# A ring of six weight slots, six chunks beside each norm, and modulation by dot products, in a two-layer hybrid block on one core

## The diff under test

There are now six slots of raw weights and high parts, and the remainder is written over the raw chunk. Chunk n + 6 is fetched when chunk n is through. The first six chunks of each input projection and of each feed-forward stage run tile by tile of the norm, in six PSUM banks (all but the last two tiles, which run chunk by chunk). In layer 0 these six chunks come from a second copy in eight slabs, one a tile, beside the rows of the two first modulation vectors. A modulation vector is now one VectorE multiply with a running sum for each feature tile, against a broadcast copy of silu(c); four tiles of the first shift are summed on TensorE. The other sums are spread one or two to a chunk. The gates, decays and scans of the recurrence are placed after the six chunks, and the loops of the feed-forward are written out.

```diff
+GRP = 6
+SLOTS_W = 6
+PE_SHIFT = 4
+IN_GRP_BANKS = [0, 1, 2, 3, 4, 5]
+UP_GRP_BANKS = [0, 1, 2, 3, 4, 6]
...
-        raw = sb("raw", [P, 2, KT * P])
-        wH = sb("wH", [P, 2, KT * P], fp32r)
-        wL = sb("wL", [P, 2, KT * P], fp32r)
+        raw = sb("raw", [P, SLOTS_W * KT * P])
+        wL = at("wL", [P, SLOTS_W * KT * P], raw_at, fp32r)
+        wH = sb("wH", [P, SLOTS_W * KT * P], fp32r)
...
 # SyncE
-            for s in range(4):
-                sp.dma_start(adaw[:, s, :], A["ada"][s]).then_inc(ada_in[s], 16)
+            for kt in range(KT):
+                sp.dma_start(stage[:, 2 * kt, :], A["ada"][KT + kt]).then_inc(stage_in[2 * kt], 16)
+                sp.dma_start(stage[:, 2 * kt + 1, :], A["ada"][kt]).then_inc(stage_in[2 * kt + 1], 16)
+                sp.dma_start(slab_of(raw, kt), A["w0"][kt]).then_inc(slab_in[kt], 16)
...
+                else:
+                    sp.wait_ge(chunk_done, n - SLOTS_W + 1)
+                sp.dma_start(chunk_of(raw, n), A["w"][n]).then_inc(w_in[slot(n)], 16)
...
 # VectorE
-                    ins = STT(out=macc[:, :], in0=adaw[:, slot, :], scalar=csil[:, kt:kt + 1], in1=macc[:, :],
-                              op0=ALU.mult, op1=ALU.add)
+            def dot_unit(tile, seg, kt):
+                STT(out=tile, in0=tile, scalar=1.0, in1=csb[:, :], op0=ALU.mult, op1=ALU.mult,
+                    accum_out=mod[:, seg, kt:kt + 1]).then_inc(ada_used, 1)
...
+            for kt in range(KT):
+                dve.wait_ge(stage_in[2 * kt], 16)
+                dot_unit(stage[:, 2 * kt, :], 1, kt)
+                if kt >= PE_SHIFT:
+                    dve.wait_ge(stage_in[2 * kt + 1], 16)
+                    dot_unit(stage[:, 2 * kt + 1, :], 0, kt)
...
+                STT(out=rt(kt), in0=xt(kt), scalar=fcol, in1=bank(6), op0=ALU.mult, op1=ALU.mult).then_inc(tmp_ready, 1)
+                dve.wait_ge(slab_hi, kt + 1)
+                TT(slab_of(wL, kt), slab_of(raw, kt), slab_of(wH, kt).bitcast(fp32), ALU.subtract).then_inc(slab_lo, 1)
...
-                    lo_chunk(n + 2, n % 2)
+                    if i > 1 or (i == 1 and l > 0):
+                        lo_chunk(n + SLOTS_W - 1)
...
-                    if LT < i <= 2 * LT:
+                    if GRP < i <= GRP + LT:
...
-                    if i == 2 * LT + 2:
+                    if i == FIRST_G + 1:
...
 # TensorE
-            def mod_sum(seg, norms):
...
-                for j in range(KT):
-                    last = nc.tensor.transpose(bank(6, 2)[:, j * P:(j + 1) * P], macc[:, j * P:(j + 1) * P],
-                                               ident[:, :])
-                last.then_inc(mod_cols, 1)
...
+            def group_products(n0, banks, k0, between=None):
+                slabs = n0 == 0
+                for kt in range(KT - 2):
+                    if slabs:
+                        pe.wait_ge(slab_lo, kt + 1)
+                    pe.wait_ge(hi_ready, k0 + kt + 1)
+                    for c, b in enumerate(banks):
+                        if kt == 0 and not slabs:
+                            pe.wait_ge(w_lo, w_no(n0 + c))
+                        mm(bank(b), block_of(wH, n0 + c, kt), hH[:, kt, :], kt == 0, False)
+                        mm(bank(b), block_of(wL, n0 + c, kt), hH[:, kt, :], False, False)
+                    if between:
+                        between(kt)
+                    pe.wait_ge(*lo_part(k0, kt))
+                    for c, b in enumerate(banks):
+                        last = mm(bank(b), block_of(wH, n0 + c, kt), hL[:, kt, :], False, False)
...
+                group_products(B, IN_GRP_BANKS, k0, shifts_between)
+                for i in range(GRP, NPROJ):
+                    if i >= GRP + 2:
                         pe.wait_ge(*proj_release(l, i - 2))
-                    tile_products(bank(i % 2), n % 2, hH, hL, ready)
-                    if 1 <= i <= LT:
-                        gates(i - 1)
+                    tile_products(bank(in_bank(i)), B + i, hH, hL)
+                    if i < GRP + LT:
+                        gates(i - GRP)
...
+                group_products(B + FFN0, UP_GRP_BANKS, conv_no(l, 1))
                 for g in range(GROUPS):
-                    with pe.Fori(0, 2) as it:
-                        for c in range(8):
...
+                    for c in range(GRP if g == 0 else 0, 2 * KT):
+                        u = g * 2 * KT + c
+                        pe.wait_ge(f_taps, l * 2 * PAIRS + u - 3)
+                        tile_products(bank(up_bank(u)), B + up_no(g, c), hH, hL)
```

More of the change, by code:

```diff
@@ L94, in build, with at @@
     with ctx:
+        top = [(nc.sbuf_base + 31) // 32 * 32]
+        def at(name, shape, offset, dt=fp32):
+            return nc.alloc_sbuf_tensor_at("sb_" + name, shape, dt, offset=offset)
         def sb(name, shape, dt=fp32):
-            return ctx.enter_context(nc.sbuf_tensor("sb_" + name, shape, dt))
+            here = top[0]
+            size = 4
+            for d in shape[1:]:
+                size *= d
+            top[0] = (here + size + 31) // 32 * 32
+            return at(name, shape, here, dt)
         def sem(name):
             return ctx.enter_context(nc.semaphore(name))
+        stage_at = top[0]
+        mH = sb("mH", [P, KT, SEQ], fp32r)
+        mL = sb("mL", [P, KT, SEQ], fp32r)
+        y = sb("y", [P, KT * SEQ])
+        I = sb("I", [P, 4, SEQ])
+        adaw = sb("adaw", [P, 2, D])
+        stage = at("stage", [P, 2 * KT, D], stage_at)
+        Adec = at("Adec", [P, 4, SEQ], stage_at + 4 * SEQ * 4)
+        xc = at("xc", [P, 4, SEQ], stage_at + (KT + 4) * SEQ * 4)
         x = sb("x", [P, KT * SEQ])
@@ L150, in build, with slot, chunk_of, slab_of @@
         xsqb = [sq[:, :], work[:, SEQ:2 * SEQ], work[:, 0:SEQ], ssq]
+        presq = [scr[:, :], vwf, work[:, :], vwf]
+        ada_slots = [adaw[:, 0, :], adaw[:, 1, :], vwf, scr[:, :]]
+        def slot(n):
+            return n % SLOTS_W
+        def chunk_of(t, n):
+            s = slot(n)
+            return t[:, s * KT * P:(s + 1) * KT * P]
+        def slab_of(t, kt):
+            return t[:, kt * SLAB:(kt + 1) * SLAB]
+        def block_of(t, n, kt):
+            if n < GRP:
+                return t[:, kt * SLAB + n * P:kt * SLAB + (n + 1) * P]
+            return t[:, slot(n) * KT * P + kt * P:slot(n) * KT * P + (kt + 1) * P]
+        def w_no(n):
+            return n - GRP + 1
         def cols_bank(m):
-            return bank(2 if m in (norm_no(0, 1), norm_no(1, 1)) else 7)
+            return bank(1 if m in (norm_no(0, 0), norm_no(1, 0)) else 7)
         def pcol(l, name, i=0):
@@ L261, in proj_release, with in_bank, gate_banks, up_bank @@
             return acc_act, l * per + sum(k not in dve_kinds for k in PROJ[:i + 1])
[L265 to L274, removed]
+        def in_bank(i):
+            return IN_GRP_BANKS[i] if i < GRP else 6 + i % 2
+        def gate_banks(j):
+            return [(0, 1), (0, 1), (2, 3), (0, 1)][j]
+        def up_bank(u):
+            return UP_GRP_BANKS[u] if u < GRP else u % 4
+        FIRST_G = NPROJ - LT
+        FFN0 = NPROJ + NOUT
+        def up_no(g, c):
+            return FFN0 + g * GSTEP + c
+        def down_no(g, j):
+            return FFN0 + g * GSTEP + 2 * KT + j
+        UNITS = {}
+        _u = 2 * KT
+        for _i in range(GRP, NPROJ):
+            UNITS[_i] = [_u]
+            _u += 1
+        for _j in range(NOUT):
+            UNITS[NPROJ + _j] = [_u, _u + 1]
+            _u += 2
+        for _g in range(GROUPS):
+            for _p in range(KT):
+                UNITS[up_no(_g, 2 * _p + 1)] = [_u]
+                _u += 1
+            for _j in range(KT if _g < GROUPS - 1 else 0):
+                UNITS[down_no(_g, _j)] = [_u, _u + 1]
+                _u += 2
+        assert _u == DEPTH * NMOD * KT, _u
+        UNIT0 = 2 * KT - PE_SHIFT
+        def unit_slot(u):
+            return u % 2 if u < 3 * KT else u % 4
+        def unit_fill(u):
+            return sum(1 for v in range(2 * KT, u + 1) if unit_slot(v) == unit_slot(u))
+        def unit_after(u):
+            later = [v for v in range(u + 1, DEPTH * NMOD * KT) if unit_slot(v) == unit_slot(u)]
+            return later[0] if later else None
         @block.sync
@@ L296, in ada_refill @@
[L296 to L306, removed]
@@ new lines, in ada_fill @@
+            def ada_fill(u):
+                sp.dma_start(ada_slots[unit_slot(u)], A["ada"][u]).then_inc(ada_in[unit_slot(u)], 16)
+            for n in range(GRP, 2 * GRP):
+                refill(n)
+            sp.wait_ge(ada_used, UNIT0)
+            ada_fill(2 * KT)
+            ada_fill(2 * KT + 1)
+            for l in range(DEPTH):
+                for i in range(NCH):
+                    if l == 0 and i < GRP:
+                        continue
+                    refill(l * NCH + i + SLOTS_W)
+                    if l == 0 and i in UNITS:
+                        for u in UNITS[i]:
+                            nxt = unit_after(u)
+                            if nxt is not None:
```

(167 more changed lines are left out.)

635 lines of the change are left out of this document (247 added, 388 removed).

## The computation

```python
def reference(x, c, ...):
    c_act = jax.nn.silu(c)
    for l in range(2):
        mod = (c_act @ ada_w[l] + ada_b[l]).reshape(bsz, 6, 1024)[:, :, None, :]
        shift_m, scale_m, gate_m, shift_f, scale_f, gate_f = ...
        h = rms_norm(x, mix_pre_g[l]) * (1.0 + scale_m) + shift_m
        proj = h @ w_in[l]                  # 1024 -> 1792: q, k, v, x_lru, gate
        attn = sliding_window_attention(rope(q), rope(k), v, sinks)   # 8 heads of 64, window 128
        lru = rg_lru(causal_dwconv(x_lru, width 4), ...) * gelu(gate)
        y = concat([rms_norm(attn), rms_norm(lru)]) @ w_out[l]        # 1024 -> 1024
        x = x + gate_m * rms_norm(y, mix_post_g[l])
        h = rms_norm(x, ffn_pre_g[l]) * (1.0 + scale_f) + shift_f
        u = causal_dwconv(h @ ffn_w_up[l], width 3)                   # 1024 -> 6144
        g, val = split(u, 2)
        y = (gelu(g) * val) @ ffn_w_down[l]                           # 3072 -> 1024
        x = x + gate_f * rms_norm(y, ffn_post_g[l])
```

## The kernel as it stood

| | |
|---|---|
| time, median of three | 1292.58 us |
| span of the profiled execution | 1290.7 us |
| its own time | one of the three runs, 1288.74 to 1295.65 us |
| TensorE busy | 1182.9 us (92%) |
| VectorE busy | 842.2 us (65%) |
| ScalarE busy | 537.7 us (42%) |
| GpSimd busy | 131.3 us (10%) |
| moved by DMA | 155.39 MB, mean 120 GB/s |
| chain that ended last | TensorE 74%, VectorE 17%, ScalarE 5%, waiting for nothing shown 2% |

### Its profile

One profiled execution on the slowest core, in us unless ns is written; L12 is line 12 of the kernel. 1 busy time (PEld: TensorE's weight loads), 2 busy tenths in 40 slices (PEclk: granted clock), 3 DMA queues, 4 the chain that ended last, 5 costly groups with the idle time before them and its releaser, 6 DMA issues.

```text
span 1290.7 us, 15736 instructions
## 1 busy us (share of the span) xinstructions
PE 1182.9 (92%) x5492; PEld 952.8 (74%) x5492; DVE 842.2 (65%) x998; ACT 537.7 (42%) x710; POOL 131.3 (10%) x115
## 2 busy tenths in 40 slices
PE   0498989799999999999979999989999999999995
PEld 0377877478888888888856777756888888888884
DVE  7778968777737783678555787566654466446654
ACT  3348453454313441344335756335542344234430
POOL 6411330200000000000012033011000000000001
PEclk9999989899999999999999998999999999999997
DMA  7643118254525453455211221411222222222221
GB/s 268 222 163 115 66 37 289 82 190 168 180 97 180 169 191 108 159 176 206 98 49 49 82 66 34 147 49 50 97 97 98 97 97 95 102 85 95 97 98 65
DMA packets 43377, 155.39 MB, mean 120 GB/s; under 512 B 5056, under 2 KB 5312, under 8 KB 43072
## 3 DMA queue, kind: packets, MB, share of 16 engines
q1 hardware_dynamic: 43184, 154.23, 34.5%
q10 hardware_dynamic: 144, 0.52, 0.1%
HBM read 152.64 MB, written 2.10 MB: 120 GB/s over the span
## 4 chain that ended last, share of the span: by engine, by line
PE 74%; DVE 17%; ACT 5%; issue 2%; POOL 1%; DMA 1%; DVEq 0%; SPq 0%; ACTq 0%
PE ps L1110 73%; DVE sb_macc L742 2%; DVE sb_y L1006 2%; DVE sb_wL L729 1%; DVE sb_x L1010 1%; DVE sb_y L801 1%; PE ps L1188 1%; ACT sb_hH L505 1%; ACT sb_wH L463 1%; ACT sb_scr L558 1%; DVE sb_hL L813 1%; DVE sb_tiny L901 1%; DVE sb_tiny L884 1%; DVE sb_y L967 1%; DVE sb_ssqv L912 0%
## 5 line engine op out<-in xcount | busy, mean ns | idle before, releaser
L1110 PE MATMUL ps<-sb_hH,sb_wH 128*128 128x512 f32 x992 | 396.2, 399 | 11.4 <-ACT sb_hH L505 8.5
L1110 PE MATMUL ps<-sb_hL,sb_wH 128*128 128x512 f32 x992 | 391.1, 394 | 4.9 <-POOL sb_hL L410 4.6
L1110 PE MATMUL ps<-sb_hH,sb_wL 128*128 128x512 f32 x992 | 389.7, 393 | 0.0
L463 ACT ACTIVATE sb_wH<-sb_raw 128x1024 fp32r<-128x1024 f32 x188 | 197.9, 1053 | 179.1 <-PE ps L1110 173.7
L729 DVE TENSOR_TENSOR sb_wL<-sb_raw,sb_wH 128x1024 fp32r<-128x1024 f32 x188 | 229.8, 1222 | 62.3 <-ACT sb_wH L463 62.0
L1110 PEld LDWEIGHTS ps<-sb_hH,sb_wH 128*128 128x128 f32 x992 | 188.6, 190 | 57.9 <-issue 20.4
L1110 PEld LDWEIGHTS ps<-sb_hL,sb_wH 128*128 128x128 f32 x992 | 187.9, 189 | 52.1 <-POOL sb_hL L410 11.5
L1110 PEld LDWEIGHTS ps<-sb_hH,sb_wL 128*128 128x128 f32 x992 | 188.7, 190 | 39.6
L1110 PE MATMUL ps<-sb_mH,sb_wH 128*128 128x512 f32 x512 | 201.9, 394 | 3.2 <-ACT sb_mH L503 3.2
L1110 PE MATMUL ps<-sb_mL,sb_wH 128*128 128x512 f32 x512 | 201.5, 394 | 0.6 <-POOL sb_mL L410 0.4
L1110 PE MATMUL ps<-sb_mH,sb_wL 128*128 128x512 f32 x512 | 201.1, 393 | 0.0
(11 more groups left out here) (174 smaller groups left out, 955.8 us busy)
## 6 DMA issues: line engine op xcount, KB each, us to landing
sb_raw<-in_w SPq DMA_DIRECT2D x188, 512.0 KB, 3.2
sb_adaw<-in_ada SPq DMA_DIRECT2D x96, 512.0 KB, 4.5
sb_x<-in_x SPq DMA_DIRECT2D x2, 1024.0 KB, 8.9
out<-sb_x SPq DMA_DIRECT2D x8, 256.0 KB, 2.1
sb_gw<-in_gw SPq DMA_DIRECT2D x1, 512.0 KB, 9.2
sb_gw<-in_gw ACTq DMA_DIRECT2D x1, 512.0 KB, 3.1
sb_par<-in_par SPq DMA_DIRECT2D x1, 320.0 KB, 3.2
sb_Adec<-in_pos SPq DMA_DIRECT2D x1, 256.0 KB, 2.7
```

The source lines that it names most:

```text
L463: nc.scalar.activation(wH[:, s, :], raw[:, s, :], ACT.Copy).then_inc(w_hi, 1)
L1110: return nc.tensor.matmul(out, a, b, start=start, stop=stop, **kw)
```

## A guess before measuring

TensorE was taken to bound the kernel, its products about 1,023 of 1,291 us. Terms of minus 20, 18, 7 and 6 and plus 3 made 1,292.6 - 48 = about 1,245 us, range 1,220 to 1,270 us.

## Measured

The kernel now needs 1.6% more time.

After the change the kernel takes 1312.18 us (median of four runs, 1309.32 to 1313.98) against 1290.73 before (median of four runs as well; the figure further up is of three). That is 1.0161 times as long, with a 95% interval of 1.0133 to 1.0188: about 21 us slower, where 48 us less had been forecast.

The account below looks back on a forecast made before the run.

Parts of the forecast that it names:

- the strongest way to slower: Both mixers: late decays and bunched taps hold softmax chains some 25 us each, start gains nothing: 1,300 us; slower: chance 0.04.
- the 18: Output projections: six slots and sums without transposes remove TensorE's wait in layer 0 and one more in each layer: minus 18.
- The mixer of layer 1: Layer 1's mixer: decays run two chunks later, so the second softmax waits for the drive: plus 3 us.
- The start: Start to first softmax: faster start, paced by transfers at 282 GB/s, partly lost to bunched taps: minus 20 us.
- the 28 us: Start: the six first chunks end near 67 us instead of about 95; about 20 reach the first softmax.
- The output projections: Layer 0's wait from 199.17 to 206.49 us goes, with one more such wait there and one in layer 1: minus 18.
- The feed-forward and its norms: Layer 0's feed-forward: eight modulation transposes of 0.87 us disappear, minus 7; three later norms: minus 2 each, so minus 6.
- The products: TensorE throughout: matmuls take 0.227 us each, a chunk of 24 costs 5.44 us; the change leaves them as they are.

## Looking back

### Why the prediction was wrong

The time fell outside the range and on the other side. The forecast held that the change could only shorten what is not products; instead the mixers grew. The main cause, shown in layer 1, is the late recurrence (gates, decays and root placed behind six chunks) together with the six chunks' accumulators, which come due at once: they cost 17.3 us there. The forecast knew both and named them as the strongest way to slower; it gave the late decays 3 us in layer 1, let the bunching leave 2 us of gain at each norm, and took 8 us off the start's gain in layer 0. In layer 0 the mixer's norm came 6.4 us later than before, though the rotated keys came 11 us earlier: 17.4 us lost in between, of which 8.6 came back with the recurrence moved. The other 8.8 us stay open: with the recurrence moved TensorE still waited 7.0 us for the rotations there, as in layer 1, which points to the bunching, but the bunching was not tried alone in layer 0.

That the measured 1,312 us lies near the forecast's way to slower is in part luck. That way was said to end at 1,300; added up from the forecast's other terms (1,292.6 less 18, 7 and 6, plus twice 25) it comes to about 1,312, but neither mixer lost 25 us, the start did gain, and the 18 did not come.

**The mixer of layer 1, forecast at plus 3 us ("the second softmax waits for the drive", the input of the recurrence's scan).** That step failed in mechanism and in size. It counted the decays as two chunks later; the gates moved by five, the root of the recurrence came 99.2 us into this stretch instead of 76.8, and the first softmax 90.5 instead of 81.8. With the recurrence moved ahead in both layers, and the six chunks left together, the kernel took 1290.87 us, the time before the change: 21 us back, in the traces 10.4 in layer 1's mixer and 8.6 before layer 0's mixer norm. With the six chunks of layer 1 run one by one and the recurrence left late, it took 1303.15 us, 9 us back. With both undone, in layer 1 alone, it took 1293.12 us and that mixer 127.9 us, against 129.3 before and 146.5 after the change. So lateness costs 10 to 11 us in layer 1 and bunching 7 to 8, nearly independent of each other. No kernel with both undone in both layers was run. The wait for the drive, which the forecast priced, is worth nothing by itself: with a score buffer of its own the second softmax started at once, and the kernel took 1313.59 us, no less than after the change.

Where the two costs arise can be read from TensorE's waits in layer 1's mixer. With the six chunks together it waited some 8 us soon after them: 8.1 us after the change, for the first sigmoid, which stood in ScalarE's program behind six splits of weights and the rotations; 7.7 us with the recurrence moved, for the rotations themselves. With the chunks run one by one this wait was gone. With the recurrence late it waited for the first softmax and its probabilities, 9.9 us after the change and 9.2 with the chunks run one by one, against 3.3 with both undone. The late order put one pair of sigmoids and one pair of decays into every chunk behind the six. Each sigmoid and each exponential then needed its own table: six loads of 1.28 us between 737.5 and 763.6 us, where the order of before had two for gates and decays. VectorE's part of the third decay stood ahead of the first softmax in its program, and both engines work in order. How much of the 10 us of lateness is the loads (four more are 5.1 us of ScalarE) and how much the order was not separated. The Trainium skill, "ScalarE: Activation LUTs", section "Table sets: the hidden batching unit", advises to batch activations by table set; this trace agrees that exponential and tanh share a load (exponential at 746.58 us, tanh at 747.34, none between) and the sigmoid needs another.

**The start, forecast at minus 20 us at the first softmax.** Measured: minus 3.25 us. The start itself gained less than the 28 us counted on: the rotated keys came 11 us earlier, and the sixth chunk was through at about 79 us, where the forecast had 67. The failed step there is the pace, which the forecast took from the transfers. They ran at 406 GB/s between 20 and 40 us, not at 282, and were nearly all landed at 40 us; the tiles then came at the pace of VectorE, whose last weight remainder was written at about 69 us. Nearly all of the group's last 36 matmuls still came behind that remainder, and TensorE's granted clock averaged 0.67 and then 0.76 of full between 66 and 78 us. Of the 11 us, some 7.7 were lost again up to the first softmax. With the recurrence moved it began at 121.13 us, so the late gates took 4.4 of them; that the bunched taps (a convolution's shifted multiply-adds) took the rest was not tested here.

**The output projections, forecast at minus 18 us.** Measured: plus 1.8 us in layer 0 and minus 2.6 in layer 1. The failed step is reading a link of the chain as idle time of TensorE. From 199.17 to 206.49 us the chain of the kernel before ran through ScalarE and VectorE, but TensorE had products to do meanwhile. The same stretch of that kernel by busy time (window, length, then TensorE, its weight loads, VectorE, ScalarE and GpSimd, clock, DMA share, GB/s):

```profile
199.17:206.49 7.32, 5.41 (x29) 4.33 (x28) 6.33 (x7) 2.98 (x5) 0.00 (x0) 1.00 0.89 268
```

Of these 29 matmuls, 21 are products and eight the short transposes. TensorE (PE) itself at the gap in those 7.32 us (start us, length us, in brackets the idle time before; DVE is VectorE):

```profile
203.09 0.39 PE L1110 MATMUL ps<-sb_mH,sb_wL 128*128 128x512 f32 x1
205.39 1.09 PE L1188 MATMUL ps<-sb_ident,sb_macc 128*128 128x128 f32 x8 [1.91 <-DVEq L748]
206.24 0.48 PE L1110 MATMUL ps<-sb_mH,sb_wH 128*128 128x512 f32 x1
```

Products ran until 203.5 us and again from 206.24 us: some 2.8 us were lost, of which 1.9 were waiting, and not 7.3. In the whole projection TensorE's waits for modulation sums were 2.5 us. So there was little to win, and the ring of six slots gave back that little: chunk n + 5 is split in the step of chunk n, but its transfer is issued only when chunk n - 1 is through, so six slots still leave one chunk's time (5.4 us) to land, and such a transfer took 6.6 to 7.4 us in the chain. ScalarE, in order, held the next evictions behind that wait. With the split three chunks ahead in layer 0 that wait was gone, the stage took 3.7 us less in the traces, and the kernel 1308.34 us.

**The feed-forward and its norms, forecast at minus 7 and three times minus 2 us.** Measured: minus 2.0 us from one norm to the next in layer 0, and 0.0 us in layer 1's feed-forward. The 7 us were eight groups of transposes of 0.87 us; the trace before has six in that stage, 5.2 us. At the norm, the six chunks did fill the gap, but the seventh waited for the taps of the first ones. The chain before and then after, in layer 1's feed-forward, whose sum for the norm came at 865.95 and 886.77 us:

```profile
882.04 83.26 PE ps L1110 x364
```

```profile
893.67 27.75 PE ps L1142 x114
...
930.73 361.14 PE ps L1142 x1584
```

Before, the steady products began 16.1 us after that sum, after the change 6.9 us: 9.2 us gained. Then the chain leaves the products for 9.3 us, most of it taps, and TensorE itself ran dry for the last of it: it waited for taps 6.2 us in the two layers together. The forecast saw this and priced what remains at 2 us; it was nothing here. In layer 0 the same gain of 8.8 us met 10.4 us of such a chain, so of the 5.2 us of transposes some 3.6 should be left; 2.0 were measured, and the rest stays open.

**What held.** The products took their 0.23 us each at the full clock.

### What to carry to other kernels

Work that fills one engine's gap makes its results come due together; look at which in-order engine has to take them, and move what hangs on them, here the gates and decays, forward at the same time. A stretch of the chain on another engine is not idle time of the bottleneck: read the bottleneck's busy time and waits in that stretch before pricing its removal. A deeper ring prefetches only as far as the distance from a slot's release to the first use of what is loaded into it, and not as far as its number of slots.

### What the runs showed of the hardware

After idle stretches TensorE's granted clock fell to 0.50 of full, the lower of its two levels (1.2 of 2.4 GHz). In layer 0 after the change (window, length, then TensorE, its weight loads, VectorE, ScalarE and GpSimd, clock, DMA share, GB/s):

```profile
91.00:97.60 6.60, 1.22 (x6) 0.68 (x5) 5.19 (x7) 6.06 (x9) 0.04 (x1) 0.83 0.00 0
```

```profile
96.00:102.00 6.00, 4.38 (x6) 2.18 (x7) 4.18 (x7) 5.46 (x10) 1.70 (x1) 0.50 0.46 162
```

TensorE was busy for 1.22 of 6.6 us, and then four gate matmuls and 24 products took 9.67 us in the chain. At the full clock the same 28 took 7.33 us just before (the row counts one neighbour more):

```profile
84.89:92.22 7.33, 7.33 (x29) 5.08 (x27) 6.00 (x10) 4.20 (x7) 0.00 (x0) 1.00 0.40 156
```

This wait of 5.4 us thus cost some 2.3 us more than its own length, an estimate from these two times.

The start's transfers reached 406 GB/s over 20 us, against 282 in the first 15 us before the change. The Trainium skill, "DMA: Bandwidth & Descriptors", section "Specifications", gives 435 GB/s as the fabric's ceiling; the trace stays under it.

A switch of ScalarE's table took 1.29 us here (745.29 to 746.58 us). The Trainium skill, "ScalarE: Activation LUTs", section "What ACT_TABLE_LOAD costs", gives the load 1283 ns, which agrees, and about 2.66 us for the whole switch, which this trace does not show: the exponential began right behind the load.
